# Three out projections in slot 3, later loads of x and of the caches, GpSimd's row bias in two parts, and sample rows evacuated in two steps

### What does this kernel compute?

```python
cond = silu(c) @ w_ada + b_ada                      # -> shift, scale, gate
h = x * (1 + scale) + shift
q_a, k_a, v_a, g_a, q_r, k_r, v_r, g_r = split(h @ w_in)
# group A: attention in a window of 128 keys, 8 q heads on 2 kv heads of 64, learned sinks
o_a = sink_attention(q_a, k_a, v_a, sinks)
# group B: retention, 4 heads of 128, chunks of 128 tokens, state S carried from chunk to chunk
q_r, k_r = rotary(q_r), rotary(k_r) * 128 ** -0.5
o_r = intra + inter                                 # (q k^T * decay) v  +  decayed q S
S = gamma ** 128 * S + (k * decay)^T v
o_r = group_norm(o_r) * gn_w                        # per head, eps 1e-5
mixed = concat(o_a * silu(g_a), o_r * silu(g_r))
y = mixed @ w_out
out = layer_norm(alpha * x + gate * y) * ln_w + ln_b   # alpha = 2 ** 0.25
# returned: out and the window of k and v and the retention state, for prompts and for samples
x_prompt (16, 2048, 1024)   x_sample (128, 8, 1024)   cache_k/v (1, 128, 128, 2, 64)
state_ret (1, 128, 4, 128, 128)   w_ada (1024, 3072)   w_in (1024, 3328)   w_out (1024, 1024)
```

### What was edited?

The out projections of units 0, 1 and 2 are all done in slot 3, that of unit 3 in slot 4 and that of unit 4 in slot 5, so that each later slot has one; `y_bank` says in which PSUM banks. In the prologue the first projection of group 1 and the mask product of unit 3 move ahead, and ScalarE's folding of the group norm's weight into `wog` is spread among its other work. The loads of `xT` for groups 2 and 3 are issued later (group 3 in slot 5), both modulations of group 2 are in slot 4, and the loads of the sample caches move from slot 6 to slot 9. GpSimd's `affine_bias` becomes `weigh_rows` (multiply by `lnw`) and `bias_rows` (add `lnb`), with the rotation's sum and the decayed keys between them, and `bias_rows` waits until VectorE has done the residual of the slot (`v_lnr`). In the sample slot ScalarE copies `oTs` in two steps, one in each of two iterations. SyncE's order of loads, turns and stores follows. Left out of the diff are the tests that dropped `outs_of`, the wait counts of slot 4 and the places of ScalarE's `scale_out`.

```diff
@@ -255,9 +255,8 @@
         TSLOT[FIRST[g] - 2] = [(g, 2), (g, 3)]
         TSLOT[FIRST[g] - 1] = [(g, 4)]
     TORDER = [(0, c) for c in range(5)] + [(1, c) for c in range(5)] + [gc for u in sorted(TSLOT) for gc in TSLOT[u]]
-    HSLOT = {0: [(1, 0, 2), (1, 2, 4), (1, 4, 6), (1, 6, 8)], 3: [(2, 0, 4)], 4: [(2, 4, 8)], 7: [(3, 0, 4)], 8: [(3, 4, 8)], 15: [(5, 0, 5), (5, 5, 8)], 18: [(6, 0, 5), (6, 5, 8)],
+    HSLOT = {0: [(1, 0, 2), (1, 2, 4), (1, 4, 6), (1, 6, 8)], 4: [(2, 0, 4), (2, 4, 8)], 7: [(3, 0, 4)], 8: [(3, 4, 8)], 15: [(5, 0, 5), (5, 5, 8)], 18: [(6, 0, 5), (6, 5, 8)],
              20: [(7, 0, 4)], 21: [(7, 4, 8)], 24: [(8, 0, 4)], 25: [(8, 4, 8)]}
-    OUTS = {3: [0, 1], 4: [2], 5: [3, 4]}
     OLD = {u: j for j, u in enumerate((5, 6, 9, 10, 18, 19, 22, 23))}
     S_PARTS = [(0, 3), (3, 6), (6, 8)]
     H_DONE = {}
@@ -287,10 +286,8 @@
     def u_bank(u):
         return 4 if u < EARLY and u % 2 == 0 else 6
-    def outs_of(u):
-        if u == 0 or u < 3:
-            return []
-        return OUTS.get(u, [u - 1])
+    def y_bank(u):
+        return 4 if u in (0, 2) else 2
     def t_at(g, c):
         return TORDER.index((g, c)) + 1
@@ -434,7 +431,8 @@
                 ins = e.matmul(bank(bk + nh), mixT[:, u % 2, kc, :], wog[:, kc, nh * 512:(nh + 1) * 512], start=kc == 0, stop=kc == 7)
             return ins
-        def out_projection(u, bk=2):
+        def out_projection(u):
+            bk = y_bank(u)
             e.wait_ge(d_mt[u % 2], turned(u))
             if u == 0:
                 e.wait_ge(d_wo[4], 16)
@@ -622,13 +620,13 @@
         early_retention(2)
         early_transposes(3)
         gate_columns(1)
+        e.wait_ge(v_sg, 3)
+        project_T(1, 0, 0)
         score_matrix(3)
         early_state(3)
-        e.wait_ge(v_sg, 3)
-        project_T(1, 0, 0)
-        early_retention(3)
         e.wait_ge(v_sg, 4)
         project_T(1, 1, 1)
+        early_retention(3)
         e.wait_ge(a_T, t_at(1, 0))
         project_T(1, 2, 0)
         e.wait_ge(a_T, t_at(1, 1))
@@ -642,18 +640,21 @@
             project(u + 1, 0, "qr", None)
             e.wait_ge(a_T, t_at(1, 3))
             project(u + 1, 1, "kr", t_zqk)
+            e.wait_ge(v_gc, EARLY - 1)
+            e.wait_ge(a_T, t_at(1, 4))
+            out_projection(0)
+            e.wait_ge(v_g0, 1)
+            e.wait_ge(v_gS, 1)
+            out_projection(1)
             e.wait_ge(a_qkrT, EARLY)
             project(u + 1, 7, "vr", t_zvr)
-            e.wait_ge(v_gc, EARLY - 1)
-            e.wait_ge(a_T, t_at(1, 4))
-            out_projection(0, 4)
-            e.wait_ge(v_g0, 1)
-            e.wait_ge(v_gS, 1)
-            project(u + 1, 2, "ga", None)
-            qk_transposes(u + 1)
             e.wait_ge(v_gy0, 1)
             e.wait_ge(v_gy, 1)
-            out_projection(1, 4)
+            out_projection(2)
+            qk_transposes(u + 1)
+            e.wait_ge(v_gy0, 2)
+            project(u + 1, 2, "ga", None)
+            e.wait_ge(v_gy, 2)
             project(u + 1, 3, "gr", t_zg)
             project(u + 1, 1, "va", t_zva)
...
...
@@ -687,9 +687,6 @@
                     scores(u, "p", t_Sp, 0)
                 if nxt:
                     project(u + 1, 0, "qr", None)
-                if len(outs) > 1:
-                    e.wait_ge(v_sg, at(u))
-                    out_projection(outs[0])
                 e.wait_ge(v_P, at(u))
                 if n > 0:
                     e.wait_ge(a_Sbf, carried(u - 1))
@@ -714,20 +711,17 @@
                     attend(u, n)
                     out_half(u - 1, 1).then_inc(t_y, 1)
                 else:
-                    if len(outs) > 1:
-                        e.wait_ge(v_gy0, at(outs[0]))
-                        e.wait_ge(v_gy, at(outs[0]))
-                    out_projection(outs[-1])
+                    out_projection(u - 1)
                     attend(u, n)
                 if nxt:
                     chunk_in_seven(u, 0)
-                    if u in TSLOT:
+                    if u in TSLOT and u != SM - 1:
                         qk_transposes(u + 1)
-                    e.wait_ge(v_gy0, at(outs[-1]))
+                    e.wait_ge(v_gy0, u)
                     project(u + 1, 2, "ga", None)
-                    if u not in TSLOT:
+                    if u not in TSLOT or u == SM - 1:
                         qk_transposes(u + 1)
-                    e.wait_ge(v_gy, at(outs[-1]))
+                    e.wait_ge(v_gy, u)
                     project(u + 1, 3, "gr", t_zg)
                     chunk_in_four(u)
                     chunk_in_seven(u, 2)
@@ -791,7 +785,7 @@
                         ins.then_inc(t_oT, 1)
                     if it == 10:
                         e.wait_ge(d_c3, 32)
-                        e.wait_ge(a_oT, 1)
+                        e.wait_ge(a_oT, 2)
                         for kv in range(2):
                             for i in range(4):
                                 ins = e.transpose(bank(4 + kv, i * 65, i * 65 + 65),
@@ -893,13 +887,13 @@
             e.wait_ge(a_shl, at(u))
             e.activation(out=o_rows(u), in_=o_rows(u), func=AF.Identity, bias=shl, scale=rsl).then_inc(a_on, 1)
-        def fold_group_weight():
-            e.wait_ge(v_gnwf, 1)
-            e.wait_ge(t_gate, 2)
-            for k in range(4):
-                src = xt[:, k, :] if k < 2 else ot[:, k - 2, :]
-                e.wait_ge(d_wo[k], 16)
-                e.activation(out=wog[:, 4 + k, :], in_=src, func=AF.Copy, scale=gnwf[:, k:k + 1]).then_inc(a_wo, 1)
+        def fold_group_weight(k):
+            if k == 0:
+                e.wait_ge(v_gnwf, 1)
+                e.wait_ge(t_gate, 2)
+            src = xt[:, k, :] if k < 2 else ot[:, k - 2, :]
+            e.wait_ge(d_wo[k], 16)
+            e.activation(out=wog[:, 4 + k, :], in_=src, func=AF.Copy, scale=gnwf[:, k:k + 1]).then_inc(a_wo, 1)
         def evacuate_mixT(u, part):
             e.wait_ge(t_mix, 1 + part)
@@ -980,28 +974,30 @@
         early_tanh(7)
         modulate(*HSLOT[0][2])
         early_carry(2)
+        modulate(*HSLOT[0][3])
         evacuate_qkrT(3)
-        modulate(*HSLOT[0][3])
         scale_groups(1)
         evacuate_T(1, 0, 0)
         evacuate_T(1, 1, 1)
+        scale_groups(2)
+        fold_group_weight(0)
+        evacuate_T(1, 2, 0)
         early_carry(3)
-        scale_groups(2)
-        evacuate_T(1, 2, 0)
+        evacuate_T(1, 3, 1)
+        fold_group_weight(1)
+        evacuate_T(1, 4, 5)
+        fold_group_weight(2)
+        fold_group_weight(3)
         scale_groups(3)
-        evacuate_T(1, 3, 1)
-        evacuate_T(1, 4, 5)
         def enter_slots():
             u = EARLY - 1
-            fold_group_weight()
             evacuate_vr(u + 1)
-            for g, k0, k1 in HSLOT[u]:
-                modulate(g, k0, k1)
+            scale_out(0)
             evacuate_qkrT(u + 1)
             tanh_gates(u + 1)
             evacuate_va(u + 1)
-            scale_out(0)
+            scale_out(1)
         for u in range(U + 2):
             live = u < U
...
...
@@ -1061,12 +1055,11 @@
                     e.copy(Sbs[it % 2].rearrange("p s e -> p (s e)"), Ssl[it % NSL]).then_inc(a_Sbs, 1)
                     if it >= 3 and it % 3 == 0:
                         evacuate_T(5, it // 3 - 1, 7 if it // 3 % 2 else 1)
-                    if it == 7:
+                    if it in (7, 8):
+                        kv = it - 7
                         e.wait_ge(t_oT, 1)
-                        for kv in range(2):
-                            ins = e.copy(oTs[:, kv * 512:(kv + 1) * 512].rearrange("p (i s j) -> p s i j", i=4, s=16),
-                                         ps[0:65, (4 + kv) * 512:(5 + kv) * 512].rearrange("p (s i j) -> p s i j", s=16, i=4))
-                        ins.then_inc(a_oT, 1)
+                        e.copy(oTs[:, kv * 512:(kv + 1) * 512].rearrange("p (i s j) -> p s i j", i=4, s=16),
+                               ps[0:65, (4 + kv) * 512:(5 + kv) * 512].rearrange("p (s i j) -> p s i j", s=16, i=4)).then_inc(a_oT, 1)
                 e.wait_ge(t_us, 16)
                 e.copy(uTs, bank(6)).then_inc(a_uT, 1)
                 evacuate_qkrT(u + 1)
@@ -1183,7 +1176,7 @@
                 e.wait_ge(d_y[u % 2], y_before(u))
             if u == 0:
                 e.wait_ge(a_wo, 4)
-            bk = 4 if u < 2 else 2
+            bk = y_bank(u)
             e.tensor_tensor(o_rows(u)[:, 0:512], bank(bk), gbc[:, 0:512], ALU.mult).then_inc(v_gy0, 1)
             e.wait_ge(t_y, at(u))
             e.tensor_tensor(o_rows(u)[:, 512:1024], bank(bk + 1), gbc[:, 512:1024], ALU.mult).then_inc(v_gy, 1)
@@ -1366,8 +1359,8 @@
         update_state(2)
         silu_early(7)
         group_stats(2)
+        retention_weights(3)
         group_centre(2)
-        retention_weights(3)
         e.wait_ge(t_gate, 2)
         e.wait_ge(d_c2, 16)
         e.tensor_tensor(gS[64:96, :], ps[64:96, 1024:2048], gbc[64:96, :], ALU.add).then_inc(v_gS, 1)
@@ -1378,10 +1371,14 @@
```

(118 more changed lines are left out.)

### What did one profiled run look like?

The page is one execution under the profiler, slowest core; times in us unless marked ns, Lnnn a source line. Parts: engine busy times, 40 slices in busy tenths (PEclk is TensorE's granted clock), DMA queues, the critical chain, the costliest instruction groups (busy, mean ns, idle before and its releaser), DMA issues.

```text
span 684.8 us, 14032 instructions; the slowest of 8 cores (676.5 to 685.6 us)
## 1 busy us (share of the span) xinstructions
PE 597.6 (87%) x4107; PEld 303.1 (44%) x4180; DVE 528.8 (77%) x1428; ACT 342.8 (50%) x559; POOL 344.4 (50%) x228
## 2 busy tenths in 40 slices
PE   0158998989889999999989899899999999999971
PEld 0124454444445544554555444444455554555440
DVE  1011887498979989899977589887988998899997
ACT  0022357665346744455575446655654665455450
POOL 4010441257686555556574066553644564456654
PEclk9999999999999999999999899999999999999996
DMA  8999999946479343337536955632633323322232
GB/s 149 201 183 179 222 183 233 255 105 173 140 178 146 76 136 70 92 90 223 172 84 215 322 190 118 222 100 56 224 84 101 86 85 86 86 85 86 78 85 108
DMA packets 68546, 97.68 MB, mean 143 GB/s; under 512 B 44056, under 2 KB 50392, under 8 KB 66040
## 3 DMA queue, kind: packets, MB, share of 16 engines
q1 hardware_dynamic: 61480, 81.58, 41.6%
q0 software_dynamic: 6992, 15.21, 14.7%
HBM read 79.99 MB, written 24.38 MB: 152 GB/s over the span
## 4 chain that ended last, share of the span: by engine, by line
PE 58%; DVE 17%; issue 8%; DMA 7%; ACT 5%; POOL 3%; DVEq 1%; POOLq 0%; another core or an unknown queue 0%; ACTq 0%; SPq 0%
PE ps L368 27%; PE ps L434 10%; PE ps L389 7%; DMA cch<-wada 5%; PE ps L411 4%; PE ps L466 2%; PE ps L419 2%; DVE rc L1172 2%; ACT hT L835 1%; DVE Eb L1238 1%; DVE Sst L1316 1%; DVE rA L1134 1%; DVE scr L1153 1%; DVE sg L1148 1%; DVE scr L1202 1%
## 5 line engine op out<-in xcount | busy, mean ns | idle before, releaser
L1475 POOL TENSOR_TENSOR ot<-ot,lnw_bc 128x1024 f32<-128x1024 f32 x30 | 71.5, 2382 | 91.6 <-ACT ot L894 80.1
L434 PE MATMUL ps<-wog,mixT 128*128 128x512 bf16 x507 | 115.3, 379 | 2.2 <-DVE sg L1148 1.8
L1495 POOL TENSOR_TENSOR qkr<-rA,rB 128x1024 bf16<-128x1024 f32 x29 | 73.3, 2526 | 16.7 <-DVE rB L1142 13.0
L434 PEld LDWEIGHTS ps<-wog,mixT 128*128 128x128 bf16 x512 | 49.7, 98 | 61.7 <-issue 2.7
L1477 POOL TENSOR_TENSOR ot<-ot,lnb_bc 128x1024 f32<-128x1024 f32 x30 | 71.2, 2374 | 4.6 <-DVE scr L1163 0.4
L1483 POOL TENSOR_TENSOR scr<-scr,smalls_s 128x1 f32<-128x1 f32 x33 | 21.1, 640 | 102.5 <-DVE scr L1210 102.5
L886 ACT ACTIVATE mixed<-rc,scr 128x128 bf16<-128x128 f32 x116 | 37.1, 390 | 63.6 <-POOL scr L1489 62.4
L368 PE MATMUL ps<-wsb_vr,hT 128*128 128x512 bf16 x229 | 55.7, 385 | 1.4 <-DVE Sst L1316 1.3
L389 PE MATMUL ps<-hT,wsb_q 128*128 128x512 bf16 x214 | 52.6, 392 | 4.8 <-DVE hT L1298 3.1
L368 PE MATMUL ps<-wsb_gr,hT 128*128 128x512 bf16 x229 | 54.5, 379 | 0.2
L368 PE MATMUL ps<-wsb_ga,hT 128*128 128x512 bf16 x219 | 52.0, 379 | 2.8 <-DVE ot L1187 1.4
(11 more groups left out here) (205 smaller groups left out, 1209.3 us busy)
## 6 DMA issues: line engine op xcount, KB each, us to landing
xT_s<-xT SPq DMA_DIRECT2D x8, 2048.0 KB, 11.0
xt<-xp SPq DMA_DIRECT2D x32, 512.0 KB, 4.4
yp<-ot SPq DMA_DIRECT2D x29, 512.0 KB, 2.6
tabt<-tabs SPq DMA_DIRECT2D x29, 128.0 KB, 3.7
wog<-wada POOLq DMA_DIRECT2D x3, 1024.0 KB, 23.4
sld<-wada POOLq DMA_DIRECT2D x2, 1024.0 KB, 43.2
sld<-srT SPq DMA_DIRECT2D x8, 256.0 KB, 5.0
xT_s<-srT SPq DMA_DIRECT2D x8, 256.0 KB, 4.9
```

The lines of the kernel that those rows point to most:

```text
L434: ins = e.matmul(bank(bk + nh), mixT[:, u % 2, kc, :], wog[:, kc, nh * 512:(nh + 1) * 512], start=kc == 0, stop=kc == 7)
L1475: e.tensor_tensor(o, o, lnw_bc[:], ALU.mult).then_inc(p_lnw, 1)
L1495: e.tensor_tensor(qkr(u).rearrange("p h d -> p (h d)"), rA[:], rB[:], ALU.add).then_inc(p_qk, 1)
```

### How fast was the old version?

| | before |
|---|---|
| time, median of 3 runs | 687.49 us (685.97 to 733.49) |
| the profiled execution's own time | 687.78 us |
| span of its eight cores | 676.5 to 685.6 us |
| granted TensorE clock, mean of each core | 0.984 to 0.993 of full speed |
| PE busy, of the page's 684.8 us span | 597.6 us (87%) |
| DVE busy | 528.8 us (77%) |
| ACT busy | 342.8 us (50%) |
| POOL busy | 344.4 us (50%) |
| DMA | 97.68 MB, mean 143 GB/s |
| chain that ended last | PE 58%, DVE 17%, issue 8%, DMA 7%, ACT 5%, POOL 3% |

### What happened to the run time?

The edit saved 1.4% of the run time.

The changed kernel takes 676.4 us (median of 4 runs, 675.6 to 677.57) against 688.17 us of the kernel before in the same comparison. The ratio is 0.9858, with a 95% interval of 0.9835 to 0.9881: faster by 1.2 to 1.65%, or some 10 us. The median of 688.17 us still holds the disturbed run of 733.49 us, which the ratio leaves out. The forecast was 683.5 us, 680 to 688.

What follows compares the result with a forecast made beforehand. TensorE was taken as the bound from slot 7 on, its idle time between 100 and 200 us as winnable: about 5.5 us removed, 1.5 us added, a gain of 4 us, giving 683.5 us, range 680 to 688 us.

Steps and rivals of the forecast that it cites:

- The six waits of 7.18 us on VectorE: TensorE's waits between 100 and 200 us: 1.97 us for unit 3's masked product, five in slots 5 and 6; about 5.5 removed.
- VectorE has one unit's output less to finish in slot 5: Slot 5: reason given for the other waits on VectorE to shrink; the residual there took 3.29 us.
- the wait of 0.85 us: Slot 5: one of the six waits; the one before the second projection was to go with that projection.
- 1 to 2 us of new waits in slot 3: Slot 3: cost of the third projection's turned-rows buffer and of gate columns waiting for the second gate product; counted as 1.5 us.
- The PE-bound slots keep their time, whatever GpSimd does there: From slot 7 on: TensorE busy 99.83 of 100 us, no matmul removed, so these slots pass the early gain on unchanged.
- GpSimd's bias, now held back, should no longer stretch the residual: Slot 5: the bias waits until VectorE's residual, which took 3.29 us, is done, so it should no longer lengthen it.
- The later loads I count as nothing: Loads issued later by the change: no effect on the time, counted as nothing.
- The split copy in the sample slot I count as nothing: Sample slot: the copy split in two steps has no effect on the time, counted as nothing.

### Why was the prediction wrong: right place, under half the size?

**The main cause.** The kernel got 10 us faster mainly because TensorE waits less in slots 2 to 6, over which the out projections are now spread evenly: these slots took 92.0 us instead of 99.6 (medians over the cores; a slot runs from one unit's score matrix on TensorE to the next), and on core 3 6.9 us of TensorE's idle time went there. Later prompt slots added 3.8 us and the sample slot took 2.2 us back. The forecast had 4 us, all from the early slots. Before the change slot 5 held two projections with their VectorE work and took 26.85 us, 3.99 us of it idle on core 3; after it 19.95 us with 0.87 us idle. Slot 3 took the third projection without getting longer, as it had 2.26 us of idle time and has none now.

How much the spread does by itself was not isolated. With GpSimd's passes in slots 4 to 6 joined again, slots 2 to 6 still took 93.3 us, so 6.3 of the 7.6 us do not need the split. The new order of the prologue is in these 6.3 us, and alone it took slots 2 and 3 from 34.2 to 33.0 us; some 5 us are left for the spread and for the places of the residual and the row passes that moved with it. From the other side, the kernel before with its row passes all but removed took 94.2 us for slots 2 to 6, 5.4 us less, though slot 5 with its two projections still took 24.76 us. The two explanations overlap, and their shares do not add up.

**The six waits of 7.18 us on VectorE were the right ones, and priced too low.** The prediction took 5.5 us as removed. Four of the waits went and two shrank to 0.57 us together, which is 6.6 us, and further waits that it had not listed went too, so TensorE's idle time in slots 2 to 6 of core 3 fell from 10.35 to 3.5 us. One of its reasons was wrong: that VectorE has one unit's output less to finish in slot 5. The residuals of both units 3 and 4 are there after the change as well (at 167.45 and 170.93 us), with their statistics; one unit's gate products, 1.3 us, are all that left. And the wait of 0.85 us stood in front of the first projection of slot 5, not the second.

**"1 to 2 us of new waits in slot 3" failed.** It was argued from two conditions, a third set of turned rows and a gate product in front of the gate columns. After the change TensorE was busy 27.80 of the 27.80 us of slot 3: both came in time. The new wait, 1.31 us for a mask product, came in slot 6 instead. By the trace of core 3 it comes from the bias that is held back: GpSimd's row power stands behind it, and VectorE waits 1.48 us for that (at 175.34 us) before the mask product.

**"The PE-bound slots keep their time, whatever GpSimd does there" failed.** It was read from one window at 99.83 of 100 us and stretched over slots that are not like it. Slots 17 to 19 had 2.4 us to give, and gave them when the kernel before got GpSimd's new order alone. There GpSimd's row passes no longer lie over VectorE's addition for the group norm (0.16 us in each instead of 0.98, 0.33 and 0.78 us) nor in front of the group norm's power. In slots 20 to 31 the same relief moved nothing. Slot 15 gave 1.4 us, with either order of GpSimd's late passes; the trace of before has TensorE waiting 1.23 us there for the rotation's sum in front of the transposes, and the change puts the gate projection ahead of them. That this is the cause was read from the traces and not isolated.

**"GpSimd's bias, now held back, should no longer stretch the residual" failed as a reason.** The residual did fall from 3.37 to 1.25 us, but the bias had not stretched it. It lay under the rotation's sum, and with the row passes cut to one column it still took 3.38 us. In the changed kernel without the wait that holds the bias back it took 1.24 us. By the traces, what helped is its new place on VectorE, behind the gate products and the attention's end, when the rotation's sum is over. What the row passes did stretch is other work of VectorE: the addition of 128x4 elements took up to 2.36 us instead of 0.16. The Trainium skill, page "SBUF — State Buffer", section "Who interferes with whom", states that a VectorE instruction with two SBUF inputs contends with a GpSimd instruction that reads SBUF; its section "SBUF: two separate sides" adds that whichever starts first keeps the shared ports for the whole instruction and the other fully blocks. The traces agree: where GpSimd's bias started 7 to 22 ns ahead of the addition, the addition lasted until the bias ended, 2.36 us; where it was 1 to 5 ns ahead, too little to block it, the addition took 0.16 us. All the row passes together cost the kernel before about 10 us: with them cut to one column the time was 0.9854 of that of the kernel before.

**"The later loads I count as nothing" failed for the loads of the caches.** With them put back in slot 6 the changed kernel took 684.25 us against 677.76, and slot 7 grew from 17.47 to 23.84 us: 4.68 us of it are a wait for a limit of the scores that two GpSimd instructions in a row blocked for 5.10 us instead of 0.7 (on core 3), and at the end of this wait the granted clock fell, to a mean of 0.63 over 4 us. GpSimd's new order alone, with the loads still in slot 6, took 686.7 us against 687.4: it won 4.8 us in other slots and lost 4.4 us in slot 7. And the changed kernel with only its changes for slots 2 to 6, that is with GpSimd's old order in the late slots, the cache loads in slot 6 and the copy in one step, took 689.7 us, 1.0016 of the kernel before: no gain at all. The move of the cache loads alone was not run; in the kernel before slot 7 had no wait that it could remove (TensorE busy for 16.95 of 16.95 us). It is what lets the other parts keep what they win. The later loads of `xT` were in every kernel with the early part and were not tested apart.

**"The split copy in the sample slot I count as nothing": the slot moved, the other way.** It got 2.2 us longer. Core 3 after the change, windows of 4 us in the middle of that slot:

```profile
365.73:369.73 4.00, 3.25 (x26) 1.78 (x26) 3.02 (x7) 2.20 (x4) 0.55 (x1) 1.00 0.96 302
369.73:373.73 4.00, 2.43 (x22) 1.11 (x21) 1.37 (x2) 1.35 (x3) 0.00 (x0) 1.00 0.97 337
373.73:377.73 4.00, 3.32 (x15) 0.99 (x15) 3.03 (x12) 1.27 (x3) 0.00 (x0) 0.58 0.89 301
377.73:381.73 4.00, 3.89 (x20) 2.07 (x21) 0.85 (x2) 2.05 (x3) 0.00 (x0) 0.57 0.85 273
```

TensorE runs out of work for part of two windows, with the DMA engines 96 and 97% busy with the states, and then its granted clock falls from 2.4 GHz to 1.2 GHz for most of the next two. Over the whole slot the mean clock of this core was 0.96 before the change and 0.92 after it; 0.04 of 39.3 us is 1.6 us lost to the low clock and 0.08 of 40.7 us is 3.3 us. The low clock is about half of the loss: in the median over the cores TensorE's busy time in this slot grew from 35.9 to 36.9 us and its idle time from 2.5 to 3.6 us. What triggers both is open: before the change three cores had no fall there and took 36.6 to 36.9 us, the others 38.0 to 39.9 us; after it all eight had one and took 39.1 to 41.7 us. Every kernel with the early part of the change had the long sample slot (medians of 40.1 to 41.8 us), also the one that had the copy in one step, and no run isolated why.

### What carries over to other kernels?

Price a slot by its own waits, not by the busy share of a long stretch: a stage at 99.8% says nothing about its neighbours. Before you name what stretches an instruction, look which instruction of the other engine it lies under: here the residual lay under the rotation's sum and not under the bias. Where GpSimd and VectorE both read two SBUF tiles, order them so that they take turns, and look first for tiny VectorE instructions with a large mean. A part that looks worthless by itself (here the place of five loads) can hold up or eat the gain of all the others, so test a bundle by taking parts out as well as by adding them alone.

### What did the runs show of the hardware?

A blocked VectorE instruction can lose more than one turn: the limit of 0.7 us started 0.12 us behind a GpSimd multiply and took 5.10 us, through that multiply (2.36 us) and the rotation's sum right behind it (2.34 us), which started without a gap. Where GpSimd's next instruction came 0.15 us after the end of the first, as in slot 4 before the change (multiply until 145.09 us, addition from 145.24 us), the limit came through in between and took 1.51 us. It goes the other way too: in the trace before the change GpSimd's decayed keys, 1.04 us when free, took 2.00 us beside VectorE's residual in slot 6. VectorE instructions that read one of their two large inputs from PSUM kept their lengths beside GpSimd: the rotation's products of 128x512 took at most 0.69 us in every kernel, also where they lay under a row pass. Five DMA loads issued by GpSimd held it for 4.4 us.
